# More first-layer experts copied to bf16 during attention, and the routing table written tile by tile

### What is the reference?

```python
for i in range(DEPTH):                                   # DEPTH = 2
    mod = (c_act @ ada_w[i] + ada_b[i])[:, None, :]
    sh_m, sc_m, gt_m, sh_f, sc_f, gt_f = jnp.split(mod, 6, axis=-1)
    h = x * (1 + sc_m) + sh_m
    y = attention(h, ...) if i % 2 == 0 else chunked_spatial_gating(h, ...)
    x = layer_norm(ALPHA * x + (1 + gt_m) * y, ...)
    h = x * (1 + sc_f) + sh_f
    y = hierarchical_moe(h, ...)      # top-1 of 4 groups, top-2 of its 8 experts
    x = layer_norm(ALPHA * x + (1 + gt_f) * y, ...)
# an expert: w_gate_up (1024 x 512), silu(gate) * up * weight, w_down (256 x 1024)
```

### What does the change do?

`CAST[0]` had 8 experts (6, 9, ..., 27), one copy in each step from step 2; it now has 14 (all odd ones from 7 to 31, and 30), one and two copies in turn, all issued in steps 2 to 11. The table scatter now does a tile or two each step instead of a whole group in one, with the last groups as before. The weights of attention are laid out on the host so that each row of a transfer is 2048 numbers (before: 1536 and 1024). GpSimd and SyncE programs go through the `Engine` wrapper too, so that their last wait sits in the instruction that follows. Layer 1's list of copies is as before.

```diff
-CAST = [[ex for ex in range(6, NE) if ex % 3 == 0][:8], [ex for ex in range(NE) if ex % 4 != 3]]
+CAST = [[ex for ex in range(6, NE) if ex % 2 == 1] + [30], [ex for ex in range(NE) if ex % 4 != 3]]
...
-    wqkv_d = din("attn_w_qkv", [D, 1536])
+    wqkvP_d = din("attn_w_qkvP", [6, 128, 2048])
...
-    wo_d = din("attn_w_o", [D, D])
+    woP_d = din("attn_w_oP", [4, 128, 2048])
...
+            def put_turn(u):
+
+                g = GROUP_OF[u]
+                t0, n = GROUPS[g]
+                return t0 + n + 1 + ((u - t0) // (1, 1, 2, 4, 4)[g])
 
             def put(l, t):
-                for part, g in route_turn(t):
-                    if part != "d":
-                        continue
-                    pool.wait_ge(*dve_route.at(l, g, "idx"))
-                    if (l, g) == (0, 0):
-                        pool.wait_ge(*ld_late.at("all"))
-                        pool.wait_ge(*tab_zero.at(1))
-                    t0, n = GROUPS[g]
-                    for u in range(t0, t0 + n):
+                for u in range(NT):
+                    if put_turn(u) == t:
+                        pool.wait_ge(*dve_route.at(l, GROUP_OF[u], "idx"))
+                        if (l, u) == (0, 0):
+                            pool.wait_ge(*ld_late.at("all"))
+                            pool.wait_ge(*tab_zero.at(1))
                         for k in range(2):
                             c = k * NT + u
-                            pool.indirect_dma_start(out=tab_d[l], out_offset=bass.IndirectOffsetOnAxis(ap=idx[:, c:c + 1], axis=0),
-                                                    in_=tokid[:, c:c + 1], in_offset=None).then_inc(*tab_put.next(l, u, k))
+                            pool(pool.queue.indirect_dma_start(out=tab_d[l], out_offset=bass.IndirectOffsetOnAxis(ap=idx[:, c:c + 1], axis=0),
+                                                    in_=tokid[:, c:c + 1], in_offset=None)).then_inc(*tab_put.next(l, u, k))
...
             for h in range(2):
-                pool.dma_start(out=Wqkv[:, 4 * h:4 * h + 4, :],
-                               in_=wqkv_d[h * 512:(h + 1) * 512, :].rearrange("(k p) n -> p k n", p=128)
-                               ).then_inc(*ld_qkv.next(h))
+                pool(pool.queue.dma_start(out=pieces(W[:, h * 6144:(h + 1) * 6144], 3), in_=rows_of(wqkvP_d[3 * h:3 * h + 3])
+                               )).then_inc(*ld_qkv.next(h))
...
-                    ex = next(casts, None)
-                    if ex is not None:
-                        cast(0, ex)
+                    for _ in range(1 + t % 2):
+                        ex = next(casts, None)
+                        if ex is not None:
+                            cast(0, ex)
...
-                    sp.dma_start(out=v, in_=wb_d[l, ex]).then_inc(*ld_wb[s].next(l, ex))
+                    sp(sp.queue.dma_start(out=v, in_=wb_d[l, ex])).then_inc(*ld_wb[s].next(l, ex))
...
-        programs = (pe_program(Engine(nc.tensor)), act_program(Engine(nc.scalar)), dve_program(Engine(nc.vector)), pool_program(nc.gpsimd),
-                    sp_program(nc.sync))
+        programs = (pe_program(Engine(nc.tensor)), act_program(Engine(nc.scalar)), dve_program(Engine(nc.vector)), pool_program(Engine(nc.gpsimd)),
+                    sp_program(Engine(nc.sync)))
```

More of the change, by code:

```diff
@@ L574, in load @@
             def load(ex):
-                pool.dma_start(out=pieces(W[:, (ex % 4) * 6144:(ex % 4 + 1) * 6144], 3), in_=rows_of(wmoe_d[l, ex])).then_inc(*dn_w[l].next(ex))
+                pool(pool.queue.dma_start(out=pieces(W[:, (ex % 4) * 6144:(ex % 4 + 1) * 6144], 3), in_=rows_of(wmoe_d[l, ex]))).then_inc(*dn_w[l].next(ex))
             def fold(ex):
@@ L579, in fold @@
                 pool.wait_ge(*dn_w[l].at(ex))
-                pool.tensor_tensor(out=wdn, in0=wdn, in1=gtbf[:].unsqueeze(1).to_broadcast([128, 2, D]),
-                                   op=ALU.mult).then_inc(*dn_fold[l].next(ex))
+                pool(pool.queue.tensor_tensor(out=wdn, in0=wdn, in1=gtbf[:].unsqueeze(1).to_broadcast([128, 2, D]),
+                                   op=ALU.mult)).then_inc(*dn_fold[l].next(ex))
             dense_begin(pool)
@@ L599, in dense_pool @@
                     pool.wait_ge(*dn_w[l].at("main", ex - 4))
-                pool.dma_start(out=pieces(v, 3), in_=rows_of(wmoe_d[l, ex])).then_inc(*dn_w[l].next("main", ex))
+                pool(pool.queue.dma_start(out=pieces(v, 3), in_=rows_of(wmoe_d[l, ex]))).then_inc(*dn_w[l].next("main", ex))
+            pool.settle()
             yield
             dense_end(pool, l)
+            pool.settle()
             yield
@@ L607, in dense_sp @@
             for t in range(NT):
-                sp.dma_start(out=x[:, t, :], in_=xd_d[t * 128:(t + 1) * 128, :]).then_inc(*dn_ld[l].next("x", t))
-                sp.dma_start(out=hTf[:, t * D:(t + 1) * D], in_=xh_d[t * 128:(t + 1) * 128, :]).then_inc(*dn_ld[l].next("h", t))
+                sp(sp.queue.dma_start(out=x[:, t, :], in_=xd_d[t * 128:(t + 1) * 128, :])).then_inc(*dn_ld[l].next("x", t))
+                sp(sp.queue.dma_start(out=hTf[:, t * D:(t + 1) * D], in_=xh_d[t * 128:(t + 1) * 128, :])).then_inc(*dn_ld[l].next("h", t))
             for t in range(NT):
                 sp.wait_ge(*dn_dve[l].at("y", (NE // 2 - 1) * NT + t))
-                sp.dma_start(out=xd_d[t * 128:(t + 1) * 128, :], in_=x[:, t, :]).then_inc(*dn_st[l].next(t))
+                sp(sp.queue.dma_start(out=xd_d[t * 128:(t + 1) * 128, :], in_=x[:, t, :])).then_inc(*dn_st[l].next(t))
             sp.wait_ge(*dn_dve[l].at("zero"))
@@ L615, in dense_sp @@
             for i in range(2 * NT):
-                sp.dma_start(out=ys_d[i * 128:(i + 1) * 128, :], in_=A0[:]).then_inc(*dn_st[l].next("zero", i))
+                sp(sp.queue.dma_start(out=ys_d[i * 128:(i + 1) * 128, :], in_=A0[:])).then_inc(*dn_st[l].next("zero", i))
+            sp.settle()
             yield
             dense_end(sp, l)
+            sp.settle()
             yield
@@ L1865, in rsqrt @@
                 pool.wait_ge(*dve_stat.at(l, t))
-                link(pool.tensor_tensor(out=dst, in0=var, in1=eps_t[:], op=ALU.add))
-                pool.tensor_tensor(out=dst, in0=dst, in1=mhalf[:], op=ALU.pow).then_inc(*pool_rstd.next(l, t))
+                link(pool(pool.queue.tensor_tensor(out=dst, in0=var, in1=eps_t[:], op=ALU.add)))
+                pool(pool.queue.tensor_tensor(out=dst, in0=dst, in1=mhalf[:], op=ALU.pow)).then_inc(*pool_rstd.next(l, t))
             def tile_rsqrt(l, t):
@@ L1879, in early @@
                 turn = wide(n)
-                pool.dma_start(out=spot[n].rearrange("p k n -> p (k n)"), in_=adaP_d[0, j, nb]).then_inc(*turn)
+                pool(pool.queue.dma_start(out=spot[n].rearrange("p k n -> p (k n)"), in_=adaP_d[0, j, nb])).then_inc(*turn)
             def rest(n):
@@ L1891, in rest @@
                 l, j, nb = REST[n]
-                pool.dma_start(out=stage[n % 2].rearrange("p k n -> p (k n)"), in_=adaP_d[l, j, nb]).then_inc(*ld_rest.next(n))
+                pool(pool.queue.dma_start(out=stage[n % 2].rearrange("p k n -> p (k n)"), in_=adaP_d[l, j, nb])).then_inc(*ld_rest.next(n))
             def cast(l, ex):
@@ L1896, in cast @@
                     pool.wait_ge(*cast_w.busy())
-                pool.dma_start(out=pieces(wb_d[l, ex], 3), in_=rows_of(wmoe_d[l, ex])).then_inc(*cast_w.next(l, ex))
+                pool(pool.queue.dma_start(out=pieces(wb_d[l, ex], 3), in_=rows_of(wmoe_d[l, ex]))).then_inc(*cast_w.next(l, ex))
             def load_expert(l, ex):
@@ L1922, in pool_program @@
+            last_row, last_result = pool.queue.to_reg(NT * 128 - 1), pool.queue.to_reg(2 * NT * 128 - 1)
+            pool(pool.queue.dma_start(out=ident[:], in_=ident_d)).then_inc(*ld_ident.next())
             pool.wait_ge(*dve_init.at("pads"))
-            pool.dma_start(out=bqkv[0:1, :], in_=bqkv_d).then_inc(*ld_bqkv.next())
+            pool(pool.queue.dma_start(out=bqkv[0:1, :], in_=bqkv_d)).then_inc(*ld_bqkv.next())
             for n in range(8):
@@ L1933, in pool_program @@
             for h in range(2):
[L1934 to L1936 removed]
+                pool(pool.queue.dma_start(out=pieces(W[:, 12288 + h * 4096:12288 + (h + 1) * 4096], 2), in_=rows_of(woP_d[2 * h:2 * h + 2])
+                               )).then_inc(*ld_wo.next(h))
             for n in range(12, 20):
                 early(n)
[L1939 removed]
+            pool(pool.queue.dma_start(out=utm[:], in_=ut_d)).then_inc(*ld_router.next("utm"))
             for l in range(2):
[L1941 to L1942 removed]
+                pool(pool.queue.dma_start(out=brr[l][0:1, :], in_=br_d[l])).then_inc(*ld_router.next("b", l))
+                pool(pool.queue.dma_start(out=wr[l][:], in_=wr_d[l].rearrange("(k p) n -> p k n", p=128))).then_inc(*ld_router.next("w", l))
             for k2 in range(4):
@@ L1948, in pool_program @@
                 w = Wo[:, 2 * k2:2 * k2 + 2, :]
-                pool.tensor_tensor(out=w, in0=w, in1=gtrow.unsqueeze(1).to_broadcast([128, 2, D]),
```

(87 more changed lines are left out.)

17 lines of the change are left out of this document (10 added, 7 removed).

### What does the profiler show before the change?

How to read it: one execution, slowest core, us unless ns; L and a number is a source line. 1 busy time by engine, 2 the same in 40 slices (tenths; PEclk the granted TensorE clock), 3 DMA queues, 4 the chain that set the end, 5 groups by cost and what they waited for, 6 DMA issues and landing times.

```text
span 2014.4 us, 26786 instructions; the slowest of 8 cores (1953.2 to 2014.4 us)
## 1 busy us (share of the span) xinstructions
PE 1283.7 (64%) x9655; PEld 784.2 (39%) x9655; DVE 1218.6 (60%) x2519; ACT 647.2 (32%) x1255; POOL 561.1 (28%) x642
## 2 busy tenths in 40 slices
PE   1578646878608544366538989788987186777700
PEld 1244423544406433244314544344443064555500
DVE  3357546776755433246357767668766465776579
ACT  1335434544313211122123435343433132222233
POOL 2131002012235332334200110211302253444246
PEclk9879878989759877777778999899989598888855
DMA  9979985945674999998882889797989869999895
GB/s 151 183 128 126 106 139 112 153 104 92 108 135 113 204 223 223 209 216 193 180 222 42 153 164 147 149 154 144 144 119 125 257 149 286 267 276 230 267 317 200
DMA packets 115693, 348.01 MB, mean 173 GB/s; under 512 B 33608, under 2 KB 33608, under 8 KB 111317
## 3 DMA queue, kind: packets, MB, share of 16 engines
q0 software_dynamic: 74832, 194.72, 58.8%
q1 hardware_dynamic: 40714, 151.41, 24.3%
HBM read 439.81 MB, written 151.14 MB: 293 GB/s over the span
## 4 chain that ended last, share of the span: by engine, by line
DVE 30%; DMA 29%; PE 24%; issue 8%; another core or an unknown queue 5%; ACT 2%; POOL 1%; SPq 1%; DVEq 0%; POOLq 0%; ACTq 0%
DMA sb_W<-moe_w 15%; PE bank L922 7%; DMA sb_W<-ys 5%; PE bank L675 3%; DMA ys<-sb_hT,sb_slots 2%; DMA xd<-sb_hT 2%; PE bank L1025 2%; DVE sb_hT L1685 2%; PE bank L772 2%; DVE sb_x L1841 2%; PE bank L904 2%; DMA sb_hT<-adaP 2%; PE bank L936 2%; PE bank L977 1%
## 5 line engine op out<-in xcount | busy, mean ns | idle before, releaser
L922 PE MATMUL bank<-sb_hT,sb_W 128*128 128x256 bf16 x1920 | 277.4, 308 | 153.6 <-DMA sb_W<-moe_w 153.3
L922 PEld LDWEIGHTS bank<-sb_hT,sb_W 128*128 128x128 bf16 x1920 | 206.0, 110 | 198.2 <-issue 157.0
L1665 DVE TENSOR_SCALAR sb_hT<-bank,sb_H 128x256 bf16<-128x256 f32 x256 | 127.1, 538 | 220.6 <-PE bank L904 203.3
L1211 ACT ACTIVATE sb_hT<-bank,sb_H 128x256 bf16<-128x256 f32 x256 | 130.4, 562 | 306.0 <-PE bank L904 292.2
L1866 POOL TENSOR_TENSOR sb_rstdt<-sb_mvt,sb_eps_t 128x1 f32<-128x1 f32 x48 | 8.9, 186 | 548.6 <-DVE sb_mvt L1428 548.6
L1025 PE MATMUL bank<-sb_W,sb_Z 128*128 128x512 bf16 x512 | 136.3, 415 | 0.0
L977 PE MATMUL bank<-sb_x,sb_Z 128*128 128x512 bf16 x512 | 125.2, 389 | 5.5 <-DVE sb_cact_rep L1766 2.8
L988 PE MATMUL bank<-sb_x,sb_Z 128*128 128x512 bf16 x512 | 121.1, 379 | 0.0
L1999 POOL DMA_INDIRECT ys<-sb_hT,sb_slots x88 | 92.1, 1047 | 98.1 <-DVE sb_hT L1685 83.3
L1221 ACT ACTIVATE sb_R<-bank 128x512 f32<-128x512 f32 x64 | 38.2, 597 | 251.8 <-PE bank L922 242.2
L936 PE MATMUL bank<-sb_W,sb_R 128*128 128x512 bf16 x480 | 116.0, 384 | 0.0
(11 more groups left out here) (279 smaller groups left out, 2795.5 us busy)
## 6 DMA issues: line engine op xcount, KB each, us to landing
wb<-moe_w POOLq DMA_DIRECT2D x32, 1536.0 KB, 22.0
sb_W<-moe_w POOLq DMA_DIRECT2D x30, 1536.0 KB
sb_W<-wb SPq DMA_DIRECT2D x30, 1536.0 KB, 13.4
sb_W<-ys SPq DMA_DIRECT2D x64, 512.0 KB, 7.7
sb_A<-adaP POOLq DMA_DIRECT2D x30, 512.0 KB, 10.0
sb_x<-xin SPq DMA_DIRECT2D x16, 512.0 KB, 7.6
xd<-sb_x SPq DMA_DIRECT2D x16, 512.0 KB, 13.7
sb_x<-gmlp_w_inP POOLq DMA_DIRECT2D x8, 1024.0 KB, 33.5
```

Source lines behind the costliest of these rows:

```text
L922: ins = pe(pe.queue.matmul(banks[b][:, f * 256:(f + 1) * 256], wgu[:, k, fc:fc + 128], hTe[i][:, k, :], start=(k == 0), stop=(k == 7)))
L1211: ins = act(act.queue.activation(out=hTe[e % 2][:, k, :], in_=banks[0][:, k2 * 256:(k2 + 1) * 256], func=AF.Identity, scale=H1[haff][:, k: ...
L1665: ins = dve(dve.queue.tensor_scalar(out=hTe[e % 2][:, k, :], in0=banks[1][:, k2 * 256:(k2 + 1) * 256], scalar1=H1[haff_i][:, k:k + 1], sca ...
```

### How fast was the old version?

| | |
|---|---|
| time, median of 3 runs | 2009.67 us (2006.78 to 2015.11) |
| profiled execution, its own time | 2015.43 us |
| its span, slowest core (5); all cores | 2014.4 us; 1953.2 to 2014.4 us |
| busy on that core: PE, DVE, ACT, POOL | 1283.7, 1218.6, 647.2, 561.1 us |
| largest entry of the chain that ended last | DMA sb_W<-moe_w, 15% of the span |
| PE idle before the gate/up matmuls of the experts | 153.3 us for DMA sb_W<-moe_w |

### What was predicted before the run?

The prediction took transfers to limit the first layer's expert stage, with transfer time left over in attention. Its terms, -27 + 12 - 6 = -21 us, gave 1989 us, with a range of 1958 to 2018 us.

### Faster or slower?

New time over old: 1.0303, so slower.

| | before | after |
|---|---|---|
| time, median | 2012.39 us | 2078.61 us |
| ratio, with its 95% interval | | 1.0303 [1.019, 1.041] |
| the same change beside the kernel before on another chip | 2024.94 us | 2056.13 us, 1.0196 [1.014, 1.026] |
| span of the slowest core in the profile | 2014.4 us | 2056.0 us |

The change made the kernel 2 to 3% slower. The medians are over all runs and the ratios over the runs outside the program's slower state; in the first measurement one of the three such runs after the change had a granted clock of 0.75 on all cores where the others had 0.82, so the second chip's 1.0196 is the firmer figure.

A forecast was written before the change was run, and what follows sets the result against it.

The forecast's parts named there:

- The gain in the experts: First layer's expert stage: six loads move from the casting queue to the plain one, 4.5 us each, 27 us gained.
- The price in attention: Attention stage: six more copies take 58 us of engine time, partly in idle time; 12 us put on the path.
- The danger was seen in the pace: Attention: two copies in every other step; they fit on average but not evenly, as slices 4 and 5 are full.
- Who pays: Attention: modulation loads and token tiles queue beside the copies; no size of their own, within the 12 us.
- The rest of the change: Table tiles spread over steps in both layers, folded waits and longer weight runs: 6 us gained, by judgement.
- The prediction's own way to a loss: Copies saturate attention; five two-copy steps lose 8 us each, 40 against 27 gained, about 2021 us; chance of slower 0.14.

### Why was the prediction wrong?

The main cause: the six added copies cost attention far more than they gave the experts. The prediction had 21 us gained; the kernel lost 2 to 3%. Attention went from 472.9 to 531.2 us (+58.3), the experts from 373.9 to 354.6 us (-19.3), as means of the eight cores. The list of copies alone, put into the kernel before, made the kernel 1.95% slower with attention at 532.1 us; the changed kernel with the old eight copies was 1.4% faster than before, with attention at 463.2 us.

1. *The gain in the experts, forecast at 27 us (six loads, each 9.6 us of all engines on the casting queue and 5.1 us on the plain one), of which most would show.* Right in kind, and the prices were right too. From first to last down projection, mean of the cores, the casting queue's engine time fell by 59.5 us and the plain queue's rose by 27.9 us, 9.9 and 4.7 us for each load. Of the 32 us saved the stage gave back 19.3 us: the waits for expert weights in the chain fell from 245 to 161 us, but waits for other things took part of their place.

2. *The price in attention, forecast at 58 us of engine time in idle time, and 12 us on the path.* This is the step that failed. It took a copy's price as fixed, 9.6 us, and the idle time as free for use; for the 12 us it had no row. The first eight copies do cost about that: with none and with eight, the rest of the change in place, the engines were busy for 275 and 361 us from 130 us to the first down projection of expert 0, 10.8 us for each copy, and attention lost 20.1 us. The six added ones brought the engine time to 477 us, 19.4 us for each, and attention lost 68 us more. Of these 116 us the engines' idle time took 41 (it fell from 102 to 60 us); the other 75 made the stretch longer. More idle time was there than the forecast's 60 to 95 us, which looked no further than slice 9 of the 40: 112 us on the profiled core between 130 and 560 us, where the engines were 74% busy. It did not help.

3. *The danger was seen in the pace: the copies were to fit on average, but not evenly.* Mostly it was the amount. Fourteen copies at one in each step, to step 15, gave back 20.6 us of the 73.4 us that the six added ones cost up to expert 0. Fourteen copies cut from 1536 to 1024 KB, in the same steps and the same number, brought attention from about 530 back to 479.2 us.

4. *Who pays.* The prediction named the modulation loads and the token tiles as sharing the engines; that was right, and they were on the path. A modulation load took 16.4 us to land where it took 9.6 us, and TensorE, which uses them in its program order between tiles, waited 38.2 us for them in place of 3.4. As a mean of the cores this wait was below 5 us with no copies, with eight and with the fourteen cut ones, and 30 to 37 us with fourteen whole ones at either pace. The stores of token tiles, on SyncE's own queue, took 22.0 in place of 12.7 us. The Trainium skill, page "DMA: Bandwidth & Descriptors", section "Issuing engines are not separate DMA queues", says that transfers of all issuing engines end up on the same 16 engines and interleave. The trace agrees: with work added to GpSimd's queue, SyncE's stores landed 9.3 us later in the median.

5. *The rest of the change, forecast at 6 us gained.* Too small where the engines have room, too large where they have none. With the old copies it was worth 1.4% [0.8%, 2.1%], and attention was 9.7 us shorter than before; with the new copies the kernel stands at 1.0196, against 1.0195 for the list alone. Which of its three parts (the table's tiles, the folded waits, the longer weight runs) gains was not tried. That the profile shows only some 11 us of it, where the times show about 29 us, stays open too.

The prediction's own way to a loss (two copies in a step saturate attention, 40 us lost against 27 gained, about 2021 us) had the right place and the right victims, but laid the loss on the pace and made it too small: 58 us were lost against 19 gained. Its count was off by one, since only four steps issue two copies. It got too small a chance because the price of a copy was taken as constant.

Why the price of a copy rises when the engines are nearly full stays open: whether it comes from the transfer engines themselves, or from the memory that all eight cores use at the same time, no run here separates.

### What carries over to other kernels?

An average price does not carry over to a stage that is nearly full, and not even the stage's own average does. Before the change attention's casting queue took 12.1 us of all engines for each 1.573 MB; by that, six more copies come to 73 us and fit into the 112 us that were idle. They cost 19.4 us each. What shows the limit is several points: run the kernel with the list in steps (here none, eight, two thirds of fourteen, fourteen), and read from the stages what each added copy costs where it goes and gives where it left. The value of moving loads forward has a knee: here the first eight copies cost 2.5 us each in attention and gave the experts 5.5 us each; the next six cost 11.3 us each and gave 3.2 us each. Look first at the small loads that the matmuls wait for in program order: here TensorE's wait for them rose from about 3 to over 30 us between eight and fourteen copies.

### What was not expected of the hardware?

A cast copy from DRAM to DRAM is not the same price everywhere, even in one stage. Eight of them took attention's engines from 0.64 to 0.81 busy, at 10.8 us of engine time each and with 20 us lost; six more, of the same size, took 19.4 us each while the engines were at 0.92. The Trainium skill, page "DMA: Bandwidth & Descriptors", section "Anatomy of one DMA", gives 2.0 us plus the bytes at 436 GB/s for a transfer of GpSimd's queue; for the 1.573 MB written that is an estimate of 5.6 us. The trace differs: a copy, which reads twice what it writes, landed 21.4 us after its issue before the change and 29.9 us after it, so on a stage this full the measured landing is what counts. No run here times a copy with nothing beside it.
